# Output stage of a hybrid encoder block: squares into dead scratch by halves, PSUM halves released singly, residual add shared by VectorE and GpSimd

## The diff under test

ScalarE writes the squares into `ybT`, whose contents are dead in this stage, and not into `yo`; so the wait for the store of `yo` moves from ScalarE to VectorE. `p_o`, `a_os` and `v_yo` now count halves: ScalarE can square the first half while TensorE makes the second, and TensorE can refill one half as soon as that half has been scaled. GpSimd's sum of the two row sums and the addition of epsilon become one operation. The residual is added by VectorE for columns 0 to 511 and by GpSimd for columns 512 to 1023; the store and the next residual load wait for both.

```diff
--- before.py
+++ after.py
@@ -236,7 +236,7 @@
         p_ut = sem("p_ut"); a_ut = sem("a_ut"); v_ut = sem("v_ut"); p_pl = sem("p_pl"); a_pl = sem("a_pl"); v_pl = sem("v_pl")
         p_za = sem("p_za"); a_za = sem("a_za"); p_mx = sem("p_mx"); v_ya = sem("v_ya")
         p_f2 = sem("p_f2"); a_f2 = sem("a_f2"); v_f2 = sem("v_f2"); g_mg = sem("g_mg")
-        p_o = sem("p_o"); a_os = sem("a_os"); g_ro = sem("g_ro"); v_yo = sem("v_yo"); g_yo = sem("g_yo")
+        p_o = sem("p_o"); a_os = sem("a_os"); g_ro = sem("g_ro"); v_yo = sem("v_yo"); g_yo = sem("g_yo"); v_yr = sem("v_yr")
         block = es.enter_context(nc.Block())
 
 
@@ -268,6 +268,7 @@
                 n = sq * NT + t
                 if n >= 2:
                     e.wait_ge(g_yo, n - 1)
+                    e.wait_ge(v_yr, n - 1)
                 e.dma_start(out=xre[:, t % 2, :], in_=x_d[sq, t * 128:(t + 1) * 128, :]).then_inc(xr_ld[t % 2], 16)
 
             e.wait_ge(v_set, 1)
@@ -288,6 +289,7 @@
                 for t in range(NT):
                     n = sq * NT + t
                     e.wait_ge(g_yo, n + 1)
+                    e.wait_ge(v_yr, n + 1)
                     e.dma_start(out=y_d[sq, t * 128:(t + 1) * 128, :], in_=yo[:, t % 2, :]).then_inc(y_st[t % 2], 16)
                     if t + 2 < NT:
                         load_res(sq, t + 2)
@@ -360,7 +362,7 @@
 
                 H = sq * NH
                 if sq > 0:
-                    e.wait_ge(v_yo, sq * NT)
+                    e.wait_ge(v_yo, 2 * sq * NT)
                 for k in range(NU):
                     unit(H, k)
                     if k == min(4, NU - 4):
@@ -561,13 +563,12 @@
                 more = sq + 1 < NSEQ
                 for t in range(NT):
                     n = sq * NT + t
-                    if t >= 2:
-                        e.wait_ge(v_yo, n - 1)
-                    else:
+                    if t < 2:
                         e.wait_ge(v_f2, 2 * (sq + 1) * 8 * NG)
                     for hf in range(2):
-                        ins = mm(ps_ot[t % 2][hf], [(mgT[:, c, t * 128:(t + 1) * 128], wout[:, c, hf * 512:(hf + 1) * 512]) for c in range(8)])
-                    ins.then_inc(p_o, 1)
+                        if t >= 2:
+                            e.wait_ge(v_yo, 2 * (n - 2) + hf + 1)
+                        mm(ps_ot[t % 2][hf], [(mgT[:, c, t * 128:(t + 1) * 128], wout[:, c, hf * 512:(hf + 1) * 512]) for c in range(8)]).then_inc(p_o, 1)
                     if more:
                         x_tile(sq + 1, t)
                         if t >= 2:
@@ -724,13 +725,13 @@
                 for t in range(NT):
                     n = sq * NT + t
                     k = t % 2
-                    e.wait_ge(p_o, n + 1)
                     if n >= 2:
-                        e.wait_ge(y_st[k], 16 * (n // 2))
                         e.wait_ge(g_ro, n - 1)
-                    yob = yo[:, k, :].bitcast(BF16)
-                    act(yob[:, 0:512], ps_ot[k][0], AF.Square, scale=0.5 * float(D ** -0.5), accum_out=sso[:, k, 0:1])
-                    act(yob[:, 512:1024], ps_ot[k][1], AF.Square, scale=0.5 * float(D ** -0.5), accum_out=sso[:, k, 1:2]).then_inc(a_os, 1)
+                    for hf in range(2):
+                        e.wait_ge(p_o, 2 * n + hf + 1)
+                        if n >= 1:
+                            e.wait_ge(a_os, 2 * n + hf - 1)
+                        act(ybT[:, hf, 0:512], ps_ot[k][hf], AF.Square, scale=0.5 * float(D ** -0.5), accum_out=sso[:, k, hf:hf + 1]).then_inc(a_os, 1)
                     if more:
                         if t + 2 < NT:
                             x_square(sq + 1, t + 2)
@@ -817,7 +818,7 @@
                 flat = lambda a: a.rearrange("p d h t -> p (d h t)")
                 e.wait_ge(v_v0, (sq + 1) * NT)
                 if sq > 0:
-                    e.wait_ge(p_o, sq * NT)
+                    e.wait_ge(p_o, 2 * sq * NT)
                 chain(e.tensor_scalar(g_mx[:, :, :, :], gf, -1.0, 0.0, ALU.mult, ALU.max))
                 e.scalar_tensor_tensor(g_af[:, :, :, :], g_mx[:, :, :, :], 2.0, gf, ALU.mult, ALU.add).then_inc(v_ga, 1)
                 e.wait_ge(a_ge, sq + 1)
@@ -1025,10 +1026,14 @@
                     if more and t + 1 < NT:
                         x_norm(sq + 1, t + 1)
                     e.wait_ge(g_ro, n + 1)
+                    if n >= 2:
+                        e.wait_ge(y_st[k], 16 * (n // 2))
                     for hf in range(2):
-                        ins = e.scalar_tensor_tensor(yo[:, k, hf * 512:(hf + 1) * 512], ps_ot[k][hf], rso[:, k, :],
-                                                     gpost[:, hf * 512:(hf + 1) * 512], ALU.mult, ALU.mult)
-                    ins.then_inc(v_yo, 1)
+                        e.scalar_tensor_tensor(yo[:, k, hf * 512:(hf + 1) * 512], ps_ot[k][hf], rso[:, k, :],
+                                               gpost[:, hf * 512:(hf + 1) * 512], ALU.mult, ALU.mult).then_inc(v_yo, 1)
+                    e.wait_ge(v_yo, 2 * n + 1)
+                    e.wait_ge(xr_ld[k], 16 * (n // 2 + 1))
+                    e.tensor_tensor(yo[:, k, 0:512], yo[:, k, 0:512], xre[:, k, 0:512], ALU.add).then_inc(v_yr, 1)
                     if more:
                         if t % 2 == 1:
                             x_evac(sq + 1, t)
@@ -1154,18 +1159,17 @@
                 for t in range(NT):
                     n = sq * NT + t
                     k = t % 2
-                    e.wait_ge(a_os, n + 1)
+                    e.wait_ge(a_os, 2 * n + 2)
                     if n >= 2:
-                        e.wait_ge(v_yo, n - 1)
+                        e.wait_ge(v_yo, 2 * n - 2)
                         e.wait_ge(g_ro, n - 1)
-                    chain(e.tensor_tensor(rto[:, k, :], sso[:, k, 0:1], sso[:, k, 1:2], ALU.add))
-                    chain(e.tensor_scalar(rto[:, k, :], rto[:, k, :], 1.0, EPS, ALU.mult, ALU.add))
+                    chain(e.tensor_scalar(rto[:, k, :], sso[:, k, 0:1], sso[:, k, 1:2], EPS, ALU.add, ALU.add))
                     e.tensor_tensor(rso[:, k, :], rto[:, k, :], mhalf[:, 0:1], ALU.pow).then_inc(g_ro, 1)
                     if more and t + 2 < NT:
                         x_root(sq + 1, t + 2)
-                    e.wait_ge(v_yo, n + 1)
+                    e.wait_ge(v_yo, 2 * n + 2)
                     e.wait_ge(xr_ld[k], 16 * (n // 2 + 1))
-                    e.tensor_tensor(yo[:, k, :], yo[:, k, :], xre[:, k, :], ALU.add).then_inc(g_yo, 1)
+                    e.tensor_tensor(yo[:, k, 512:1024], yo[:, k, 512:1024], xre[:, k, 512:1024], ALU.add).then_inc(g_yo, 1)
 
             e.dma_start(out=wv[:, :, 256:272], in_=rows(win_d, 7168, 16)).then_inc(wg_ld, 16)
             load_wv(0)
```

## The computation

```python
def rms_norm(x, g):
    xf = x.astype(jnp.float32)
    y = xf * lax.rsqrt(jnp.mean(xf * xf, axis=-1, keepdims=True) + EPS)
    return (y * g.astype(jnp.float32)).astype(x.dtype)

def hybrid_layer(x, ...):                      # x: [16, 2048, 1024] float32
    h = rms_norm(x, norm_pre_g)
    proj = jnp.einsum('bsd,de->bse', h, w_in)  # 9232 columns
    ...
    merged = jax.nn.sigmoid(g_a + b_merge[0]) * p_a + jax.nn.sigmoid(g_b + b_merge[1]) * p_b
    out = jnp.einsum('bsd,de->bse', merged, w_out.astype(merged.dtype))
    return x + rms_norm(out, norm_post_g)
```

## Baseline

| what | before |
|---|---|
| median of 3 runs | 1999.78 us (1996.33 to 2277.09) |
| profiled execution, its own time | 1998.8 us |
| span of its slowest core (core 2) | 1997.4 us |
| spans of the 8 cores | 1973.1 to 1997.4 us |
| PE busy | 1792.4 us (90%) |
| DVE busy | 915.8 us (46%) |
| ACT busy | 750.0 us (38%) |
| POOL busy | 497.3 us (25%) |
| middle output stage | from about 939 to 1037 us |
| last output stage | from about 1902 us to the end |

### Its profile

How to read it: one execution, slowest core, us unless ns; L and a number is a source line. 1 busy time by engine, 2 the same in 40 slices (tenths; PEclk the granted TensorE clock), 3 DMA queues, 4 the chain that set the end, 5 groups by cost and what they waited for, 6 DMA issues and landing times.

```text
span 1997.4 us, 34252 instructions; the slowest of 8 cores (1973.1 to 1997.4 us)
## 1 busy us (share of the span) xinstructions
PE 1792.4 (90%) x10105; PEld 947.1 (47%) x10290; DVE 915.8 (46%) x2421; ACT 750.0 (38%) x1623; POOL 497.3 (25%) x687
## 2 busy tenths in 40 slices
PE   3889999997899999998779999999878999999965
PEld 2435555554444544444334556565544454444422
DVE  3436757574652411112761675766647242111122
ACT  4545555553322312112435555555433132211122
POOL 2102213030220123233760030302213010332245
PEclk9999999995899999999999999999769999999999
DMA  9120302111340643341752012110120244432245
GB/s 225 43 32 1 44 12 32 24 22 22 54 54 1 64 64 29 35 42 66 237 205 32 1 22 33 23 22 12 22 43 1 32 48 60 43 38 26 22 148 190
DMA packets 138337, 106.19 MB, mean 53 GB/s; under 512 B 70064, under 2 KB 121392, under 8 KB 138032
## 3 DMA queue, kind: packets, MB, share of 16 engines
q0 software_dynamic: 123760, 51.42, 22.2%
q1 hardware_dynamic: 14400, 52.57, 7.8%
HBM read 138.62 MB, written 16.78 MB: 78 GB/s over the span
## 4 chain that ended last, share of the span: by engine, by line
PE 75%; DVE 8%; issue 7%; POOL 4%; DMA 4%; ACT 2%; DVEq 1%; POOLq 0%; SPq 0%; ACTq 0%
PE ps_u L305 28%; PE ps_b L305 20%; PE ps_n L305 11%; PE ps_s L305 5%; PE ps_p L305 5%; PE ps_y L305 3%; DMA xin<-x 3%; POOL yo L1168 2%; DVE yo L1029 2%; DVE diag L811 1%; PE ps_n L527 1%; PE ps_s L401 1%; DVE ksc L863 1%; POOL rso L1163 1%; ACT tmp L596 1%
## 5 line engine op out<-in xcount | busy, mean ns | idle before, releaser
L305 PE MATMUL ps_u<-xT,wqk 128*128 128x512 bf16 x984 | 238.6, 385 | 9.8 <-DMA wqk<-w_in 3.9
L305 PE MATMUL ps_b<-wog,xT 128*128 128x512 bf16 x990 | 239.2, 382 | 2.6 <-issue 1.1
L1146 POOL TENSOR_TENSOR mgT<-tA,tB 128x512 bf16<-128x512 f32 x64 | 80.8, 1263 | 324.6 <-DVE tB L1018 324.6
L305 PE MATMUL ps_u<-qkpre,diag 128*128 128x512 bf16 x612 | 150.9, 378 | 6.2 <-ACT qkt L596 4.8
L1110 POOL TENSOR_SCALAR cbf<-cst,gx 128x512 bf16<-128x512 f32 x120 | 83.7, 697 | 292.6 <-DVE cst L881 264.3
L305 PEld LDWEIGHTS ps_u<-xT,wqk 128*128 128x128 bf16 x1024 | 96.9, 99 | 109.3 <-issue 16.3
L305 PEld LDWEIGHTS ps_b<-wog,xT 128*128 128x128 bf16 x1024 | 96.2, 98 | 102.4 <-issue 3.3
L881 DVE SCALAR_TENSOR_TENSOR cst<-cst,gx,ps_p 128x512 f32<-128x512 f32 x168 | 125.6, 747 | 13.3 <-DVE ktok L936 2.8
L624 ACT CAST qkpre<-ps_u 128x512 bf16<-128x512 f32 x128 | 74.8, 586 | 145.8 <-PE ps_u L305 143.7
L936 DVE COPY ktok<-ps_s 128x256 bf16<-128x256 bf16 x128 | 37.2, 291 | 189.5 <-PE ps_s L401 188.3
L305 PE MATMUL ps_b<-wv,xT 128*128 128x256 bf16 x768 | 124.0, 315 | 0.0
(11 more groups left out here) (190 smaller groups left out, 3399.3 us busy)
## 6 DMA issues: line engine op xcount, KB each, us to landing
xin<-x SPq DMA_DIRECT2D x32, 512.0 KB, 6.9
xre<-x SPq DMA_DIRECT2D x32, 512.0 KB, 4.4
y<-yo SPq DMA_DIRECT2D x32, 512.0 KB, 2.9
wqk<-w_in POOLq DMA_DIRECT2D x16, 512.0 KB, 7.5
wog<-w_in POOLq DMA_DIRECT2D x16, 512.0 KB, 8.8
w<-w_in POOLq DMA_DIRECT2D x32, 256.0 KB, 5.1
wv<-w_in POOLq DMA_DIRECT2D x8, 512.0 KB, 7.9
wu<-w_in POOLq DMA_DIRECT2D x2, 2048.0 KB, 15.8
```

Source lines behind the costliest of these rows:

```text
L305: ins = e.matmul(out, l, r, start=(i == 0), stop=(i == n - 1))
L1146: e.tensor_tensor(mgT[:, oc, g * 512:(g + 1) * 512], tA[:, k, :], tB[:, k, :], ALU.add).then_inc(g_mg, 1)
```

## Measured

Run time went down by 1.2%.

The changed kernel takes 0.9881 of the time of the kernel before (95% interval 0.9833 to 0.9929), about 24 us less. The medians, 1989.45 us against 1998.05 us, show less because two of the four runs of the changed kernel had one die at a lower clock; the ratio leaves such runs out. The profiled execution took 1970.17 us.

What follows compares the result with a forecast made beforehand. It took a GpSimd-VectorE ring, not TensorE, to bound the last output stage: 1999.8 - 19 (15 periods) - 2 (last tile) - 5 (middle stage) = 1974 us, range 1964 to 1986.

Steps and rivals of the forecast that it cites:

- The ring: Last output stage: GpSimd's add 2.35, first sum to power 0.69, power to next add 2.27; period 5.27 us.
- near TensorE's own work: Last output stage: the new period, put at 3.9 to 4.1 us, would be near TensorE's work in a tile.
- 0.35 us less: Last-stage ring: one of two small operations ahead of the power goes, half of 0.69 us.
- 1.17 less: Last-stage ring: GpSimd adds 512 columns instead of 1024, half of 2.35 us.
- the 3.75 of the sum: Last-stage period before allowing for the adds slowing each other: 5.27 - 1.17 - 0.35 = 3.75 us.
- The sign that I named for it: VectorE's pre-normalisation, started just after a GpSimd add, took 2.98 us: the two engines may slow each other.
- not 19: Last output stage: 15 periods times 1.27 us gives 19 us saved.
- The 2 us that I gave the last tile: Last tile: one square, a shorter add and a small operation fewer behind its matmuls save 2 us more.
- the 5 us I allowed: Middle output stage: earlier residual add starts the next x load earlier; 0.3 us a tile, 5 us over 16.
- the 21 that I counted: Last output stage's whole saving: 19 us from its 15 periods and 2 us from its last tile.
- The way to a slower kernel: VectorE's add delays the next normalisation: middle stage loses 21 us, last gains only 10, ending at 2011 us.

## Looking back

### Why the prediction was right in its total and wrong in its terms

The main cause of the measured outcome: in the last output stage a ring between GpSimd (residual add, sums, power) and VectorE (scaling) sets the pace of a tile, and splitting the residual add between the two engines took GpSimd's add from 2.35 to 1.51 us. The ring went from 5.27 to 4.40 us and the stage from 97.5 to 82.2 us, 15.3 of the 25.3 us by which the mean span of the cores fell. Another 8.3 lie in the stretch that holds the middle output stage (9.8 in the stage itself, while the stretch behind it took 1.8 more), and 1.7 lie ahead of anything that the change touches. The split could pay fully only together with the other parts:

| kernel | last stage, us | its period | middle period | whole, ratio to before |
|---|---|---|---|---|
| before | 97.5 | 5.33 | 6.41 | 1 |
| all but the split | 95.9 | 5.25 | 6.23 | 0.9984 |
| split alone | 90.8 | 4.91 | 5.78 | 0.9951 |
| split, squares in yo, halves, fused sum | 89.2 | 4.88 | 5.62 | 0.9889 |
| split, squares in scratch | 88.8 | 4.79 | 5.77 | 0.9909 |
| whole change | 82.2 | 4.43 | 5.76 | 0.9881 |
| whole change, next x loaded ahead of the store | 82.5 | 4.44 | 5.25 | 0.9847 |
| whole change without VectorE's half of the add | 79.1 | 4.19 | 5.51 | one run |

"Halves" means that PSUM results and scaled columns are handed on by half tiles. The stage times are means over the eight cores of one execution each. By the whole time the kernels with the split are hardly told apart (the interval of the whole change, 0.9833 to 0.9929, overlaps with every other one of theirs); what separates them is read from the stages.

- **The ring was named rightly.** I said that GpSimd and VectorE bound the last stage, not TensorE. (The parts of the ring as I listed them, 2.35, 0.69 and 2.27, add up to 5.31 and not 5.27: the next small sum begins 0.04 us before the add ends.) With VectorE's half of the residual add left out, GpSimd's add fell from 1.51 to 1.26 us and the period from 4.41 to 4.16: what is taken from GpSimd's add comes off the period whole. TensorE's work for a tile is 3.61 us, so my "near TensorE's own work" for a period of 3.9 to 4.1 was wrong; it waited 0.79 us in each tile even at 4.40.
- **The fused sum was the largest miss in the ring.** I counted 0.35 us less for one of the two small operations ahead of the power. From sum to power it is 0.24 less, but the fused operation begins 0.13 later after the add, which leaves 0.11. And a cost stood nowhere in my sum: VectorE now waits for the store of the output, and starts 0.08 later after the power. With everything but the split in place the ring was 5.24 us, was 5.27.
- **GpSimd's add: the collision was allowed for, by luck to its size.** I counted half of 2.35 us, 1.17 less; alone the half add takes 1.26, so 1.09 less. For VectorE's add beside it I gave no term of its own, but lifted the period from the 3.75 of the sum to 3.9 to 4.1. The total used 4.00, and the 0.25 us in it is what the collision cost (1.51 against 1.26), but no row had given that figure. The sign that I named for it went the other way: VectorE's normalisation of 2.98 us, 1.27 at its shortest, began after GpSimd's add, and the add beside it kept its 2.35. Together: 4.00 us forecast, plus 0.24 for the sum, 0.08 for the half add and 0.08 for the moved wait is the 4.40 measured.
- **Who begins first decides who loses.** The Trainium skill's page "SBUF — State Buffer", section "Who interferes with whom", says that a VectorE instruction with two SBUF inputs contends with a GpSimd instruction that reads SBUF, that the ports which they share are an exclusive lock, and that issue order decides who blocks. The traces agree in direction: when VectorE's add of 0.68 us began 0.28 ahead of GpSimd's, they overlapped by 0.40 and GpSimd lost 0.25; when it began 0.03 ahead (the scaling handed on by whole tiles), the overlap was 0.66 and GpSimd lost 0.52; when GpSimd began 0.32 ahead (in one tile of each core with the split alone), GpSimd lost nothing and VectorE 0.81. Each loss is about 0.15 us less than the overlap.
- **So the period came out at 4.43, not 3.9 to 4.1 us,** and 15 periods of 0.90 gave 13.4 us, not 19. The 2 us that I gave the last tile are right as a number (15.3 less 13.4 is 1.9) but not in their place: 0.9 lie behind the start of the last add, and 1.0 ahead of the first add, in the first tile.
- **The middle stage gave more than the 5 us I allowed.** Its period fell by 0.65 us, not 0.3. I had said that an earlier add starts the next x load earlier, since that load is issued behind the store. With each x load issued ahead of the store wait, the period fell further, from 5.76 to 5.25 us, down to TensorE's own work in a tile. So the change left this ring binding. VectorE's half of the add had its price there as well: without it the period was 5.51 us. How the 0.65 divides among an earlier store, a shorter add and a freer VectorE (below) was not taken apart.
- **The total stands near by luck.** 1974 us was 26 less, and about 24 less was measured. The last stage gave 15.3 us against the 21 that I counted, the middle stretch 8.3 against 5, and 1.7 of the span came from a part that the change does not touch.
- **I missed that the squares had to leave yo.** My sum gave no value to it. Before, six cores had their squares done before GpSimd asked for them in all of 15 tiles or all but one; on the other two, with stores of 3.8 us in the median, GpSimd already waited for squares in 7 or 8 of 15 tiles. In the shorter ring this wait binds everywhere: with the squares back in yo in the changed kernel, the last stage took 6.9 us more, its median store to landing 3.6 us in the slowest core's trace, and GpSimd waited for squares in 8 to 13 of 15 tiles. With the split alone, moving the squares to scratch gave 2.0 us (90.8 to 88.8); without the split it is a part of the 1.6 us that all but the split brought.
- **The way to a slower kernel did not come about.** I had feared that VectorE's added operation would delay its normalisation in the middle stage. The normalisation became shorter, from a mean of 2.86 to 1.93 us there, because GpSimd's add beside it is shorter: it was 2.79 us with GpSimd's add whole and all else of the change in place, and 1.87 to 1.96 in each kernel with the half add. So, in spite of 0.68 us of new work in a tile, the durations of VectorE's instructions there add up to 4.57 us a tile, where they were 4.62.

### What to carry to other kernels

Write the ring of a stage as a sum of start-to-start distances, and give each overlap that the change creates a term of its own. After shortening a ring, look for the next one that closes behind it (here a store of 2.6 to 4 us behind squares written into the output buffer): moving those squares brought 2 us when only the split was in place, and 7 when the ring had become shorter still. Look at every core for this, as two of the eight showed the second ring already before the change. When two engines must share a residual, let the one off the ring begin first by as much as it can: GpSimd's add lost 0.52 us when both began together, 0.25 when VectorE began 0.28 us ahead, and nothing when it began 0.57 us ahead.

### What the runs showed of the hardware

Merging two tiny GpSimd operations into one whose second addend is read per partition saved 0.11 us on a ring, of the 0.69 from first sum to power: the merged one took 0.30 us instead of 0.19 and began 0.13 us later after a long add (2.44 against 2.31 from start to start). The cause of the later start was not tried.

A GpSimd add of 128x512 f32 took 1.26 us alone, over half of the 2.35 us for 128x1024. A VectorE normalisation of 128x1024 that takes 1.27 us at its shortest had a mean of 2.86 us in the middle stage beside GpSimd's whole add, and 1.93 beside the half add.
